# Sparse attention beside the gate projections: where scores, turn and values stand, and in what order ScalarE evicts them

**Profiler page.** The page is one execution under the profiler, slowest core; times in us unless marked ns, Lnnn a source line. Parts: engine busy times, 40 slices in busy tenths (PEclk is TensorE's granted clock), DMA queues, the critical chain, the costliest instruction groups (busy, mean ns, idle before and its releaser), DMA issues.

```text
span 1285.4 us, 22079 instructions
## 1 busy us (share of the span) xinstructions
PE 1240.1 (96%) x9364; PEld 1085.7 (84%) x9364; DVE 899.6 (70%) x1433; ACT 640.4 (50%) x966; POOL 69.8 (5%) x43
## 2 busy tenths in 40 slices
PE   6999999999999999999999989999999999999997
PEld 4788998888888898778888879999898977788886
DVE  7456886766665677666665568989999766666555
ACT  3443446554444545655445545343455556655553
POOL 0022000002000051000100010000000000000000
PEclk9999999999999999999999999999999999999999
DMA  9542202775655373327565546455544443365550
GB/s 324 150 130 85 81 4 91 234 235 184 203 184 185 127 243 122 131 87 242 182 201 184 188 144 204 129 181 180 164 132 164 139 156 120 113 208 186 193 180 33
DMA packets 156355, 206.36 MB, mean 161 GB/s; under 512 B 9952, under 2 KB 129888, under 8 KB 156128
## 3 DMA queue, kind: packets, MB, share of 16 engines
q1 hardware_dynamic: 156256, 204.94, 48.2%
HBM read 202.83 MB, written 1.05 MB: 159 GB/s over the span
## 4 chain that ended last, share of the span: by engine, by line
PE 72%; DVE 19%; ACT 7%; issue 2%; DMA 0%; DVEq 0%; SPq 0%; ACTq 0%
PE PS L599 15%; PE PS L551 11%; PE PS L552 11%; PE PS L553 11%; PE PS L604 8%; DVE WW L2190 6%; PE PS L972 4%; DVE PH L2800 4%; ACT WW L1544 2%; PE PS L903 1%; DVE PA L2436 1%; PE PS L943 1%; ACT Xb L1583 1%; PE PS L676 1%; DVE PH L2818 1%
## 5 line engine op out<-in xcount | busy, mean ns | idle before, releaser
L2190 DVE TENSOR_TENSOR WW<-RG,WW 128x2048 fp32r<-128x2048 f32 x164 | 381.0, 2337 | 141.3 <-ACT WW L1544 141.1
L1544 ACT ACTIVATE WW<-RG 128x2048 fp32r<-128x2048 f32 x164 | 311.2, 1907 | 25.2 <-PE PS L553 24.4
L599 PE MATMUL PS<-AHL,WW 128*128 128x512 f32 x864 | 216.9, 392 | 0.5 <-DVE WW L2190 0.5
L551 PE MATMUL PS<-AHL,WW 128*128 128x256 f32 x704 | 203.3, 289 | 2.6 <-DVE AHL L2236 1.8
L552 PE MATMUL PS<-AHL,WW 128*128 128x256 f32 x704 | 199.1, 283 | 0.0
L553 PE MATMUL PS<-AHL,WW 128*128 128x256 f32 x704 | 199.1, 283 | 0.0
L599 PEld LDWEIGHTS PS<-AHL,WW 128*128 128x128 f32 x864 | 157.0, 189 | 30.1 <-DVE WW L2190 0.9
L551 PEld LDWEIGHTS PS<-AHL,WW 128*128 128x128 f32 x704 | 134.9, 192 | 5.3 <-issue 3.7
L552 PEld LDWEIGHTS PS<-AHL,WW 128*128 128x128 f32 x704 | 135.0, 192 | 1.7 <-issue 1.4
L553 PEld LDWEIGHTS PS<-AHL,WW 128*128 128x128 f32 x704 | 134.9, 192 | 0.0
L604 PEld LDWEIGHTS PS<-AHL,WW 128*128 128x128 f32 x864 | 118.4, 190 | 8.8
(11 more groups left out here) (375 smaller groups left out, 1825.3 us busy)
## 6 DMA issues: line engine op xcount, KB each, us to landing
RG<-in_ffn_w_in SPq DMA_DIRECT2D x44, 1024.0 KB, 5.2
RG<-in_w_ff SPq DMA_DIRECT2D x32, 1024.0 KB, 5.5
RG<-in_w_in SPq DMA_DIRECT2D x30, 1024.0 KB, 5.2
RG<-in_ffn_w_down SPq DMA_DIRECT2D x22, 1024.0 KB, 4.9
RG<-in_w_rkv SPq DMA_DIRECT2D x12, 1024.0 KB, 6.5
RG<-in_moba_w_qkv SPq DMA_DIRECT2D x12, 1024.0 KB, 6.5
RG<-in_w_o SPq DMA_DIRECT2D x4, 1024.0 KB, 7.9
RG<-in_wx_kv SPq DMA_DIRECT2D x4, 1024.0 KB, 5.5
```

The source lines that it names most:

```text
L551: e.matmul(o, lh, rh, start=start, stop=False)
L599: e.matmul(PS[b][:, :].rearrange("p (a t) -> p a t", a=2), wh, AHL[:, :, k * 256:k * 256 + 256], start=k == 0, stop=False)
L1544: s.activation(WH[hi_n % NW], ring(SPLIT[hi_n]), ACT.Copy, bias=0.0, scale=1.0).then_inc(s_hi, 1)
L2190: v.tensor_tensor(WL[lo_n % NW], ring(SPLIT[lo_n]), WH[lo_n % NW].bitcast(F32), ALU.subtract).then_inc(s_lo, 1)
```

**Old kernel.**

| | us |
|---|---|
| median of 3 runs | 1288.02 (1287.43 to 1288.23) |
| the profiled execution | 1287.18 |
| its span | 1285.4 |
| TensorE busy in the span | 1240.1 (96%) |
| VectorE busy | 899.6 (70%) |
| ScalarE busy | 640.4 (50%) |
| mean granted TensorE clock | 0.997 of full |

**Reference program.**

```
z = n @ w_in[l]
c_a, c_g, q, k, v, qi, ki, wi, gc_logit, ga_logit = _split_cols(z, IN_SIZES)
g_conv = jax.nn.sigmoid(gc_logit + bg_conv)
g_attn = jax.nn.sigmoid(ga_logit + bg_attn)
y_conv = _conformer_conv(c_a, c_g, conv_w[l], conv_b[l], conv_ln_g[l], conv_ln_b[l], w_conv_out[l])
y_attn = _dsa_attention(qh, kh, vh, qih, ki, wih) @ w_attn_out[l]
h = h + (g_conv * y_conv + g_attn * y_attn) @ w_mix_out[l]
```

**Modification.** On TensorE, for g0 to g6, the step is cut in two. Scores and values, S(n+2) and V(n-1), stay in front of the gate piece; the turn T(n) moves between the two halves of it. At g7 the order stays as it was. On ScalarE the copy P(n) moves with it: from the head of iteration n to a place behind E(n+2), while O(n-1) stays at the head. No instruction is added or removed, on any engine, and VectorE's and SyncE's streams are the same as before.

```diff
-            def attention(A, i):
+            def attention(A, i, scores=True, turn=True):
                 at = A.at
-                if i < A.nh:
+                if i < A.nh and scores:
...
-                if 2 <= i < A.nh + 2:
+                if 2 <= i < A.nh + 2 and turn:
...
-                if i >= 3:
+                if i >= 3 and scores:
...
-                step2() if n < 7 else None
+                attention(A2, heads, turn=False) if n < 7 else None
...
                 chan_piece(name, 4 + n % 4, 0)
-                if n == 7:
+                if n < 7:
+                    attention(A2, heads, scores=False)
+                    heads += 1
+                else:
                     step2()
                 chan_piece(name, 4 + n % 4, 1)
...
-            turned_heads(A2, 2)
             dsa_v(1, (6, 7), 'vb1', 8)
             for n in range(8):
                 name = f'gc{n}' if n < 4 else f'ga{n - 4}'
-                if n:
-                    turned_heads(A2, 2 + n)
+                if n == 7:
+                    turned_heads(A2, 9)
+                else:
+                    heads_out(A2, 2 + n)
...
                 ahead(name, 1 if n == 7 else 2)
                 exped(A2, 2 + n)
-                if n == 7:
+                if n < 7:
+                    probs_turned(A2, 2 + n)
+                else:
                     attention(A2, 10)
```

More of the change, by code:

```diff
@@ L1686, in ffn, with probs_turned @@
                         ahead(f'f{f}d{j - 1}', 1 if j == n else 2)
-            def turned_heads(A, i):
+            def probs_turned(A, i):
                 at = A.at
@@ L1694, in turned_heads, with heads_out @@
                     s.activation(A.PT[:, h % 2, 0:A.W], PS[A.banks[2 + h % 2]][:, 0:A.W], ACT.Copy, bias=0.0, scale=1.0).then_inc(s_pta, 1)
+            def heads_out(A, i):
+                at = A.at
                 if i >= 3:
@@ L1700, in turned_heads @@
                         s.activation(dst, PS[A.banks[4 + (h // A.od) % 2]][:, 0:256], ACT.Copy, bias=0.0, scale=1.0).then_inc(s_oa, 1)
+            def turned_heads(A, i):
+                probs_turned(A, i)
+                heads_out(A, i)
             def exped(A, i):
```

**Outcome.** The kernel now needs 0.55% more time.

The changed kernel takes 1294.55 us (median of 6 runs, 1293.97 to 1295.86), the kernel before 1287.46 (median of 6, 1287.39 to 1288.23): a ratio of 1.0055, 95% interval 1.0044 to 1.0066. It is 7.1 us slower. The span of the profiled execution grew from 1285.4 to 1292.2 us. The forecast was 1295.4 in a range of 1292.0 to 1298.5; it stood on the first median of the kernel before, 1288.02, which more runs moved to 1287.46.

A forecast was written before the change was run, and what follows sets the result against it. VectorE was taken to bound the changed stage, TensorE what follows. A delay of 5.7 us at `conv_var` plus 1.7 for the clock gave 7.4, so 1295.4 us against the median 1288.02, range 1292.0 to 1298.5.

The forecast's parts named there:

- What bounds the stage: VectorE bounds the changed stage, TensorE within a microsecond; removing T's 4.2 us of waits gains at most 0.6 and 0.2.
- Step 1: At g1, V(0) waits for P(0) behind E(2), starting at 928.95 instead of 922.12; TensorE stands still 8.0 us.
- Step 2: On VectorE, the splits in iterations 1, 2 and 4 come about 0.4 us later; E(7) at 967.4, not 966.16.
- Step 3: V(5), in front of g6, starts 7.9 us late; `conv_mean` is then 5.9 us late and `conv_var` about 5.7.
- Step 4: TensorE's clock halves in g1 after the stall: 2.0 us lost, 1.7 of it kept; 0 if the clock holds.
- Step 5: Behind `conv_var` the order is unchanged and TensorE is the bound, so the whole delay of 7.4 us reaches the end.
- The rival *faster: P comes in time where VectorE keeps up with TensorE at g0; -0.8 to -2.9 us, 1285.1 to 1287.2; chance 0.04.

The follow-up runs named there:

- the two with the split first: Kernel before with ScalarE's order P, O, split, tanh, rounding, E: 1285.77 us (ratio 0.9984); the same plus TensorE's turn between the halves: 1284.97 us (0.9982).
- the two light kernels: Kernel before and changed kernel, each with VectorE's convolution taps narrowed to 32 of 256 columns (7/8 of the convolution left out): 1279.45 and 1283.27 us.
- the light one with the split ahead: Changed kernel with taps narrowed to 32 of 256 columns and ScalarE's weight split moved to the head of its iteration: 1279.42 us, ratio 0.9939.

**Why the prediction was right, and where it was not.**

**What bounds the stage: right.** TensorE's own move gained nothing (1.0000), and two microseconds off VectorE's waits gained two. In four kernels (before, TensorE's move alone, and the two with the split first) `conv_mean` starts 0.55 to 0.60 us behind the last tap.

**Step 1: right.** V(0) was put at 928.95 and came at 929.30, which is 928.85 without the offset, after 7.97 us where the sum had 8.0. (By the rows S(3) ended at 921.14, which would have made it 7.8; it ran 0.3 us earlier than before, as the turn no longer stood in front of it at g0.)

**Step 2: right, in size too, but it did not see what it described.** The sum made three splits late by 0.4 us each and E(7) by 1.2, all without the clock. The kernel that holds the clock with extra matmuls shows just that. VectorE's waits for a split in its stage are 0.41, 1.08, 1.08 and 1.10 us, where the kernel before has none, 0.69, 0.68 and 0.69; and its E(7) starts at 967.22 against 966.16, while its maximum of head 1 is 0.11 us earlier than before: 1.2 us late (VectorE's first such wait, then ScalarE's E(7)):

```profile
931.91 2.29 DVE L2207 TENSOR_TENSOR WW<-RG,WW 128x2048 fp32r<-128x2048 f32 x1 [0.41 <-ACT WW L1551]
```
```profile
967.22 0.40 ACT L1723 ACTIVATE PH<-PH,ST 128x128 f32<-128x128 f32 x1 [3.22 <-DVE ST L2413]
```

In the changed kernel itself the first wait was 1.14 us: V(0) ran at half clock, 1.22 us instead of 0.60, and O(0) and the split stand behind it. So the clock reached VectorE one split earlier than the sum had it, which charged the clock to g1 alone and expected some 3 us at the next split; that one was 1.38. And I had called the delays of VectorE three slips of a stream with little slack. They were the visible side of a closed ring with a period of 7.7 and 8.3 us.

**Step 3: right.** `conv_mean` was put 5.9 us late without the clock and 7.6 with it; it was 7.15 late, 6.7 without the offset. With the clock held it was 5.7 late (988.56, and 0.11 for the offset), where the sum had 5.9. The taps ended 4.3 us later (983.46 + 3.25 = 986.7 against 982.4), with 3.4 us to spare, so TensorE was the bound, as forecast.

**Step 4: right that the clock falls; its size is open between 1 and 2 us.** I took 2.0 us lost and 1.7 kept. In the profiled execution the half clock lasted from 925.4 to 932.2 us, but more than half of that fell into the stall, for which the sum had no place; 2.9 us were work, 1.4 were lost. V(1) came at 938.10, against 937.1 by the sum without a clock fall, with the offset: 1.0 kept, as in the comparison with the kernel that holds the clock. By the medians of these two kernels, however, it is 1.8. The profiled execution is the fastest of the six, and the lengths differ from run to run (2.9, 4.5, 5.8 and 5.9 us of work at half clock behind four stalls of 4.7 us or more). The mean granted clock was 0.994 in it and 0.992 in the slowest of the six, 1295.86 us, so more time at half clock is a likely source of the spread of 1.9 us.

**Step 5: right.** `conv_var` was 6.8 us late (999.29 against 992.53), the span grew by 6.8.

So the number was not luck: the kernel that holds the clock takes order and clock apart, and there the order came out at 5.7 us at `conv_mean`, where the sum had 5.9, and the clock at 1.0 to 1.8, where it had 1.7. Of the 0.85 us between the forecast and the median, 0.56 is the moved median of the kernel before. What was lucky is the ground for the clock's fall: the 3.04 us stall of the earlier trace rows is followed by a fall in only ten of the fourteen traces (last section).

**The rival *faster* was wrong in its condition.** It said that the change pays where VectorE keeps up. With VectorE unloaded it cost 3.8 us. What decides is whether the copy stands behind an exponential that depends, over the split, on the values behind the same copy. The forecast didn't rest on this, but the reader would have carried the wrong rule away.

**What to carry to other kernels.**

When an instruction is moved behind another one on an in-order engine, ask what the other one waits for: here a 0.5 us copy was put behind an exponential that waited for a lagging VectorE, and a whole gate piece was queued behind the copy. Then follow the chain until it either ends or comes back to where it began. If it comes back, add up the links: a ring whose sum exceeds the pace of the bounding engine costs its excess in every iteration, however little each engine is loaded, and here cutting it at either of two links took away nearly all of the excess. And before waits are removed from an engine, look what it arrives at next: moving the turn away from TensorE's 4.2 us of waits was worth nothing, since behind them it met VectorE's last tap.

**What was new about the hardware.**

**For the shorter stalls the length did not tell whether the clock falls.** The same stall of 3.04 us near the start stands in all fourteen traces. In ten of them the clock fell in it or within 1.5 us behind it; in four (the two light kernels, the light one with the split ahead, and the kernel before with the split first) it stayed full. The last of these, its row and the windows behind it:

```profile
24.41 0.47 PE L551 MATMUL PS<-VS 128*128 128x512 f32 x1 [3.04 <-DVE VS L2466]
```
```profile
25.00:26.00 1.00, 1.00 (x6) 1.00 1.16 385
26.00:27.00 1.00, 1.00 (x6) 1.00 1.11 423
```

A shorter wait was enough elsewhere. All fourteen traces have a wait of 1.75 us that ends between 770.9 and 772.3; in five of them, the changed kernel's among them, the clock fell at its end or right behind it, in nine it did not. The changed kernel's row and one window:

```profile
771.27 0.36 PE L551 MATMUL PS<-AHL,WW 128*128 128x256 f32 x1 [1.75 <-DVE AHL L2249]
```
```profile
772.00:773.00 1.00, 1.00 (x7) 0.50 1.10 350
```

**Where it fell, and for how long.** In the four stalls of 4.7 us or more it fell every time, 2.2 to 4.0 us into the stall (4.0 in the changed kernel, 921.3 to 925.4), so that part of the time at half clock costs nothing. Behind the two waits of V(0) of 3.2 us it fell 0.3 and 0.8 us after work had begun and stayed low for 3.4 us of work. Behind the three stalls of 8 us it was 2.9, 4.5 and 5.8 us of work, behind the one of 4.7 us 5.9. A stall of 8 us can thus lose less through the clock than one of 3 us.
